# Value products of two attention tiles in one run, and the first reloaded keys apart from their values

### What is the reference?

```python
# prompt, per head: compressed blocks, selected blocks (all causal at 512 tokens), window of 512
p_c = masked_softmax(q @ kc.T * sc, c_end <= qpos);  o_c = p_c @ vc
p_s = masked_softmax(q @ ks.T * sc, causal);         o_s = p_s @ vs
p_w = masked_softmax(q @ kw.T * sc, causal);         o_w = p_w @ vw
o = g0 * o_c + g1 * o_s + g2 * o_w
# decode, per sequence n of 8: the same over 4096 cached tokens (32 pages of 128, read by a
# page table) and a cached window of 512; 16 of 65 blocks are kept by the scores of p_c
```

### What was edited?

1. The value products of a wide tile (even number) and of the narrow one after it are computed together, at the step that the narrow one had before; the steps of wide tiles have none. `PTb` becomes four places, two of 2x512 and two of 2x256 columns, in the same 3,072 columns.
2. The seven pages of sequence 0 in the last unit are scored two a step from its first step (2, 2, 2, 1), and not one a step.
3. For sequence 1, keys and values are loaded in separate transfers: the keys of six pages, the values of four, the keys of the last two, the values of the last four. Its scores wait for the keys alone. The places (`k_homes`, `v_homes`) and the waits for them are reordered.

```diff
--- before.py
+++ after.py
@@ -1616,7 +1616,7 @@
         best, best2, cstat = take_ring(8), take_ring(8), take_ring(2)
         assert ring_at[0] <= 2 * KT * CHUNK
         ring_at[0] = 2 * KT * CHUNK
-        PTb = take_ring(3 * 2 * TP).rearrange("p (s h n) -> p s h n", s=3, h=2)
+        PTb_ = take_ring(3 * 2 * TP)
         pmask = take_ring(TP + 4 * NC_P)
         causal4, pcmp_add = pmask[:, 0:TP], pmask[:, TP:]
         gates5 = gates.rearrange("p t (g r c) -> p t g r c", g=G, r=R)
@@ -1635,6 +1635,19 @@
         def heads_of(i):
             return (0, 1) if is_tile[i] else (0,)
 
+        def PTb(i, h):
+            wide = TP if tile_no[i] % 2 == 0 else TP // 2
+            o = tile_no[i] % 4 // 2 * 3 * TP + tile_no[i] % 2 * 2 * TP + h * wide
+            return PTb_[:, o:o + wide]
+
+        def values_of(i):
+            if not 3 <= i < U + 3:
+                return []
+            j = i - 3
+            if not is_tile[j]:
+                return [j]
+            return [j - 1, j] if tile_no[j] % 2 else []
+
         in_pm = sem("in_prompt_masks")
         pe_a, act_a, dve_a = sem("pe_attn"), sem("act_attn"), sem("dve_attn")
         def values_first(i):
@@ -1646,9 +1659,9 @@
                 names += [("s", i)]
             if 2 <= i < U + 2:
                 turns = [("t", i - 2, h) for h in heads_of(i - 2)]
-                names += [("pv", i - 3)] + turns if values_first(i) else turns
-            if i >= 3 and not values_first(i):
-                names += [("pv", i - 3)]
+                names += [("pv", j) for j in values_of(i)] + turns if values_first(i) else turns
+            if not values_first(i):
+                names += [("pv", j) for j in values_of(i)]
         PE3 = Order(names)
         names = ["cexp0"]
         for i in range(U + 2):
@@ -1794,7 +1807,7 @@
                     for g2 in range(2):
                         o = br * KVW + (u // 4) * P + g2 * DH
                         last = pe.matmul(ps[g2 * DH:g2 * DH + DH, OB, t * P:t * P + P], vv[:, n, o:o + DH],
-                                         PTb[:, tile_no[i] % 3, g2, n * P:n * P + P], start=False,
+                                         PTb(i, g2)[:, n * P:n * P + P], start=False,
                                          stop=(br == 1 and n == t), skip_group_check=True)
             last.then_inc(pe_a, PE3.one(("pv", i)))
 
@@ -1814,9 +1827,9 @@
             s = (t + 1) * P
             for h in range(2):
                 act.wait_ge(pe_a, PE3[("t", i, h)])
-                if tile_no[i] >= 3:
-                    act.wait_ge(pe_a, PE3[("pv", max(j for j in range(i) if is_tile[j] and tile_no[j] == tile_no[i] - 3))])
-                act.activation(PTb[:, tile_no[i] % 3, h, 0:s], ps[:, TB + h, 0:s], ACT.Copy).then_inc(act_a, AC3.one(("e", i, h)))
+                if tile_no[i] >= 4:
+                    act.wait_ge(pe_a, PE3[("pv", max(j for j in range(i) if is_tile[j] and tile_no[j] == tile_no[i] - 4))])
+                act.activation(PTb(i, h)[:, 0:s], ps[:, TB + h, 0:s], ACT.Copy).then_inc(act_a, AC3.one(("e", i, h)))
 
         def prompt_max(dve, i):
             b, t = tile_no[i] % 4, steps[i][1]
@@ -2136,8 +2149,8 @@
         page_homes = halves(cring_slots)
         z0, z1, c0, c1, s0, s1, s2, s3 = page_homes
         vv0, vv1 = halves([vv_[:, 0:SLOT]])
-        k_homes = ring[0:4] + [vv0, vv1, c0, s0]
-        v_homes = [ring[5], ring[6], ring[7], ring[9], LAST_KEYS, z0, z1, c1] + [ring[8], ring[10], ring[11], ring[4], s1, s2, HEAD_KEYS, s3]
+        k_homes = [ring[5], ring[6], ring[0], ring[1]] + [vv0, vv1, c0, s0]
+        v_homes = [ring[8], ring[7], ring[2], ring[3], LAST_KEYS, z0, z1, c1] + [ring[9], ring[10], ring[4], ring[11], s1, s2, HEAD_KEYS, s3]
         first_k, first_v = page_homes + [ring[4]], page_homes + [HEAD_KEYS]
         PTr = ph_[:, 0:3 * TP].rearrange("p (s n) -> p s n", s=3)
         top[0] = mark_end
@@ -2158,7 +2171,7 @@
             for h in range(2):
                 v_count[h][values_sem(n, i)] += 32 if i < NG else 16 * h
                 v_total[h, n, i] = v_count[h][values_sem(n, i)]
-                if n and i < NG:
+                if n > 1 and i < NG:
                     continue
                 k_count[h][keys_sem(n, i)] += 32 if i < NG else 16 * (1 - h)
                 k_total[h, n, i] = k_count[h][keys_sem(n, i)]
@@ -2186,8 +2199,12 @@
                 eng.wait_ge(pe_c, PC_["pool", NB - 1, NG // 2 + i // 2])
             elif n == 0:
                 eng.wait_ge(pe_a, PE3["t", 3 * SU, 0])
+            elif at == 0:
+                eng.wait_ge(pe_a, PE3["t", U - SU, 0])
+            elif at == 1:
+                eng.wait_ge(pe_a, PE3["pv", U - SU])
             elif at < 4:
-                eng.wait_ge(pe_a, PE3["t", tile_step[at - 4], 1])
+                eng.wait_ge(pe_a, PE3["t", tile_step[at - 6], 1])
             elif at < 6:
                 eng.wait_ge(pe_a, PE3["pv", U - 1])
             elif at < KR:
@@ -2202,16 +2219,14 @@
                 eng.wait_ge(scored, i + 1)
             elif n == 0:
                 eng.wait_ge(pe_a, PE3["s", 4 * SU - 1])
-            elif at < 4:
-                eng.wait_ge(pe_a, PE3["t", tile_step[at - 4], 1])
-                if at == 2:
+            elif at == 10:
+                eng.wait_ge(scored, NG + 1)
+            elif at <= 4 or 8 <= at <= 11:
+                eng.wait_ge(pe_a, PE3["pv", U - 1])
+                if at == 1:
                     eng.wait_ge(dve_c, DC_["sel", NB - 1])
-            elif at == 4 or 8 <= at < 11:
-                eng.wait_ge(pe_a, PE3["pv", U - 1])
-                if at == 10:
+                if at == 11:
                     eng.wait_ge(dve_a, DV3["m", U - 1, 1])
-            elif at == 11:
-                eng.wait_ge(scored, NG + 1)
             elif at == 14:
                 eng.wait_ge(valued, NJ)
             elif at < KS:
@@ -2242,6 +2257,20 @@
                     lo = (2 * half + j) * KVW
                     eng.dma_start(values_home(n, i)[:, lo:lo + KVW], page_of(ids[2 * d + j])[:, KVW:2 * KVW])\
                         .then_inc(v_in[half][values_sem(n, i)], 16)
+
+        def load_apart(eng, half, part):
+
+            if part == 0:
+                for pair in range(3):
+                    load_keys(eng, half, 1, pair)
+            elif part == 1:
+                for pair in range(2):
+                    load_values(eng, half, 1, pair)
+            elif part == 2:
+                load_keys(eng, half, 1, 3)
+            else:
+                for pair in range(2, 4):
+                    load_values(eng, half, 1, pair)
 
         def load_kv(eng, half, n, pair):
             ids = page_ids(eng, 0, ((n * (NG // 2) + pair) * 2 + half) * GP)
@@ -2264,6 +2293,9 @@
             wait_values_home(pool, n, NG)
             pool.dma_start(values_home(n, NG), v["win_kv"][n, :, HALF:2 * HALF]).then_inc(v_in[1][values_sem(n, NG)], 16)
 
+        def inside_of(i):
+            return [x for x in range(INSIDE) if U - SU + x // 2 == i]
+
         def scores_bank(n, i):
             return i % 2 if n == 0 and i < INSIDE else 2 + i % 2
 
@@ -2271,7 +2303,7 @@
 
             if i < NG:
                 for h in range(2):
-                    if n:
+                    if n > 1:
                         pe.wait_ge(v_in[h][values_sem(n, i)], v_total[h, n, i])
                     else:
                         pe.wait_ge(k_in[h][keys_sem(n, i)], k_total[h, n, i])
@@ -2316,9 +2348,9 @@
         def pe_values(pe, n, at):
             j = JS[at]
             pe.wait_ge(copied, n * NJ + at + 1)
-            if n == 0 and j < NG:
+            if n <= 1 and j < NG:
                 for h in range(2):
-                    pe.wait_ge(v_in[h][values_sem(0, j)], v_total[h, 0, j])
+                    pe.wait_ge(v_in[h][values_sem(n, j)], v_total[h, n, j])
             if j == NG:
                 pe.wait_ge(v_in[1][values_sem(n, NG)], v_total[1, n, NG])
             if at == 0:
@@ -2485,7 +2517,10 @@
                 load_values(sp, 0, 0, pair)
             for n in range(1, NB):
                 for pair in range(NG // 2):
-                    load_kv(sp, 0, n, pair)
+                    if n == 1:
+                        load_apart(sp, 0, pair)
+                    else:
+                        load_kv(sp, 0, n, pair)
                 load_window_keys(sp, n)
                 sp.wait_ge(tile_done, n)
                 sp.dma_start(rows_all, v["out_tiles"][n]).then_inc(tile_in, 16)
@@ -2514,7 +2549,10 @@
                 load_values(pool, 1, 0, pair)
             for n in range(1, NB):
                 for pair in range(NG // 2):
-                    load_kv(pool, 1, n, pair)
+                    if n == 1:
+                        load_apart(pool, 1, pair)
+                    else:
+                        load_kv(pool, 1, n, pair)
                 load_window_values(pool, n)
             pool.wait_ge(win_out, 32 * NB)
 
@@ -2526,8 +2564,9 @@
             for i in range(U + 3):
```

(18 more changed lines are left out.)

### What does the profiler show before the change?

The page is one execution under the profiler, slowest core; times in us unless marked ns, Lnnn a source line. Parts: engine busy times, 40 slices in busy tenths (PEclk is TensorE's granted clock), DMA queues, the critical chain, the costliest instruction groups (busy, mean ns, idle before and its releaser), DMA issues.

```text
span 1217.5 us, 25231 instructions
## 1 busy us (share of the span) xinstructions
PE 1160.9 (95%) x9077; PEld 740.8 (61%) x9077; DVE 487.7 (40%) x1500; ACT 424.7 (35%) x1079; POOL 206.2 (17%) x347
## 2 busy tenths in 40 slices
PE   3899999999989999999999999999999979999995
PEld 1677774666767757567777656655555434445552
DVE  1544032345441430202300666656667623433345
ACT  3322113233221321010110465666666434444442
POOL 0000000000000011112211222222223344433400
PEclk8899999999999999999989999999999999999998
DMA  9654435303036112225035756776676499999972
GB/s 378 288 208 173 159 134 203 139 1 139 1 155 214 69 69 74 74 74 194 8 107 181 274 200 227 272 273 225 241 259 219 139 357 357 356 356 353 355 260 79
DMA packets 97015, 238.76 MB, mean 196 GB/s; under 512 B 12794, under 2 KB 50812, under 8 KB 92540
## 3 DMA queue, kind: packets, MB, share of 16 engines
q1 hardware_dynamic: 73468, 164.95, 38.0%
q0 software_dynamic: 23424, 72.21, 17.0%
HBM read 227.57 MB, written 17.05 MB: 201 GB/s over the span
## 4 chain that ended last, share of the span: by engine, by line
PE 88%; DMA 6%; DVE 3%; SPq 1%; issue 1%; ACT 1%; DVEq 1%; ACTq 0%
PE ps L412 28%; PE ps L423 7%; PE ps L1252 5%; PE ps L2292 5%; PE ps L1892 5%; PE ps L2441 4%; PE ps L1756 4%; DMA wring<-in_weights 3%; PE ps L1796 3%; PE ps L1779 3%; PE ps L2332 3%; PE ps L2313 3%; DMA wring<-in_win_kv 1%; PE ps L1577 1%; PE ps L1928 1%; PE ps L394 1%
## 5 line engine op out<-in xcount | busy, mean ns | idle before, releaser
L412 PE MATMUL ps<-arena,wring 128*128 128x288 f32 x1408 | 364.0, 416 | 2.2 <-DMA wring<-in_weights 2.2
L412 PEld LDWEIGHTS ps<-arena,wring 128*128 128x128 f32 x1408 | 267.4, 193 | 85.9 <-issue 14.2
L1736 POOL DMA_DIRECT2D arena<-in_cmp_pages x128 | 71.4, 558 | 237.7 <-PE ps L1899 135.7
L423 PE MATMUL ps<-wring,arena 128*128 128x512 f32 x192 | 90.1, 604 | 0.0
L1827 DVE CUSTOM_DVE_ANT_0 wring<-ps,wring 128x128 f32<-128x128 f32 (+3 forms) x128 | 57.6, 488 | 72.0 <-PE ps L1756 71.7
L2378 DVE CUSTOM_DVE_ANT_1 arena<-ps,small 128x512 f32<-128x512 f32 x64 | 44.3, 693 | 97.1 <-PE ps L2292 97.1
L1819 ACT ACTIVATE wring<-ps 128x128 f32<-128x128 f32 (+3 forms) x128 | 49.1, 435 | 84.2 <-PE ps L1779 84.1
L1805 ACT ACTIVATE wring<-wring,arena 128x128 f32<-128x128 f32 (+3 forms) x128 | 70.6, 559 | 4.0 <-DVE arena L1827 4.0
L2354 ACT ACTIVATE arena<-arena 128x512 f32<-128x512 f32 (+1 forms) x88 | 56.9, 648 | 40.6 <-DVE arena L2394 40.6
L2365 ACT ACTIVATE arena<-ps 128x512 f32<-128x512 f32 x72 | 43.0, 597 | 80.7 <-PE ps L2313 80.7
L1892 PE MATMUL ps<-arena 128*32 128x256 f32 x1024 | 68.2, 382 | 0.0
(11 more groups left out here) (391 smaller groups left out, 1622.7 us busy)
## 6 DMA issues: line engine op xcount, KB each, us to landing
wring<-in_weights SPq DMA_DIRECT2D x27, 2048.0 KB, 10.5
arena<-in_cmp_pages SPq DMA_DIRECT2D x128, 256.0 KB, 4.8
arena<-in_cmp_pages POOLq DMA_DIRECT2D x128, 256.0 KB, 5.8
wring<-in_kv_pages SPq DMA_DIRECT2D x56, 256.0 KB, 7.7
wring<-in_kv_pages POOLq DMA_DIRECT2D x56, 256.0 KB, 7.0
arena<-in_kv_pages POOLq DMA_DIRECT2D x56, 256.0 KB, 7.1
arena<-in_kv_pages SPq DMA_DIRECT2D x56, 256.0 KB, 11.4
out_win_k_out<-in_win_kv SPq DMA_DIRECT2D x8, 512.0 KB, 12.1
```

The source lines that it names most:

```text
L412: last = pe.matmul(out[:, 0:HT], w[:, k, ct * P:ct * P + P], moving[k][:, half * HT:half * HT + HT], start=(k == 0), stop=(k == KT - 1))
L423: last = pe.matmul(main, tokens, w[:, k, :], start=(k == 0), stop=(k == KT - 1))
L1736: eng.dma_start(cring[page_slot(q)][:, 2 * half + j, :], v["cmp_pages"][bass.ds(ids[2 * d + j], 1)] .rearrange("o p c -> (o p) c")).then_i ...
```

### What were the times without the change?

| | us |
|---|---|
| median of 3 runs | 1221.73 (1216.88 to 1222.3) |
| the profiled execution | 1219.12 |
| its span | 1217.5 |
| TensorE busy | 1160.9 (95%) |
| VectorE busy | 487.7 (40%) |
| ScalarE busy | 424.7 (35%) |
| GpSimd busy | 206.2 (17%) |

### Faster or slower?

The edit cost 0.55% of the run time.

The changed kernel takes 1227.96 us (median of 20 runs, 1223.41 to 1233.99) against 1219.86 us (20 runs, 1216.76 to 1225.54): the ratio is 1.0055, 95% interval 1.0041 to 1.0069. By this ratio it is slower by 6.7 us (the two medians lie 8.1 us apart), where no change was forecast. Its profiled execution took 1230.21 us, 11 us more than the profiled one of before, so the profile shows a long one of its runs.

The account below looks back on a forecast made before the run. TensorE was taken to bound the prompt, and the wait for sequence 1's window keys the stretch after it. A prompt within some 2 us of before and 2 to 3 us gained past it gave 1219 us, range 1211 to 1226.

Parts of the forecast that it names:

- the bytes ahead of them stay the same: Past the prompt: the bytes queued before sequence 1's window keys, last in their queue and 17.68 us in landing, would not change.
- keys apart and smaller transfers: Past the prompt: earlier scoring by TensorE and smaller transfers perhaps sharing the queues better, together 2 to 3 us of gain.
- TensorE would score earlier and then wait longer for the window: Past the prompt: with keys apart TensorE scores sequence 1 sooner, but waits longer for its window keys; no separate size given.
- from sequence 1 on nothing changes: Decode from sequence 1 on: TensorE paces itself, busy 168.23 of 170 us, so no change there.
- The prompt: Prompt, bound by TensorE: joined runs save 2.4 us, new waits for VectorE cost 2.4 to 4.8; within some 2 us of before.
- Joined runs: Prompt units: a pair in one run saves about 0.15 us; two pairs in 8 units give 2.4 us.
- waits for VectorE's maxima: Prompt units: TensorE waits 0.3 us or so for row maxima, once or twice a unit, 2.4 to 4.8 us in all.
- The way to the slower side: Prompt: four exposed 0.3 us waits a unit, 9.6 us against 2.4 saved, no gain behind; 1229 us; chance of slower 0.15.

### Why was the prediction wrong?

**The main cause.** The change cuts each load of decode sequence 1 into two transfers and reads the page numbers twice, once for the keys and once for the values; each reading stops a queue's issuing for 1.4 us. With only the loads put apart the kernel takes 1226.3 us (ratio 1.0056) and the DMA moves 272 GB/s, not 347, between 970 and 1000 us. With the same loads, order and places but the numbers read once it takes 1222.63 us (1.0018), and the kernel before with nothing but two transfers a page and second readings takes 1227.09 us (1.0055). On GpSimd's queue 32 transfers of 0.58 us and 8 readings of 1.37 us make 29.5 us, in which both queues hand out 64 x 128 KB = 8.4 MB, or 284 GB/s; an issue that slow cannot fill a DMA that moved 347 to 357 before. By this sum it takes both, the transfers and the readings: two transfers a page alone, with 4 readings, make 24 us or 349 GB/s, and ran at 344 GB/s and 1220.62 us (ratio 0.9989). Second readings with whole transfers were not run; 16 transfers of 0.71 us and 8 readings would make 22.3 us, an estimate, which would still feed the DMA.

**The step that failed.** The prediction took the stretch past the prompt as bound by the bytes ahead of sequence 1's window keys ("the bytes ahead of them stay the same"), gave keys apart and smaller transfers 2 to 3 us of gain, and let nothing change from sequence 1 on. The bytes were the same; their rate was not. The long landing time of the window keys, 17.68 us, was rightly read as a full queue, but it was not asked how far the queue's issuing was ahead, though the diff doubles the reading of page numbers and the transfers. With the loads apart alone the kernel lost 6.8 us, where 2 to 3 us of gain stood: that term had the wrong sign. In the two profiles the gain itself came to nothing (46.82 us before and 46.92 after from the end of the prompt to the second tile of the output product, output tile 1), and the loss fell where nothing was forecast, between output tiles 1 and 2, the stretch in which decode sequence 1 is turned and multiplied by its values: 27.88 us before, 34.63 after.

**That TensorE would score earlier and then wait longer for the window** was right: the change has one wait of 9.19 us there. Not seen was what follows: the granted clock fell to 0.50, 1.2 GHz, after TensorE had stood idle from 998.5 to 1007.65 us, and the sixteen matmuls of output tile 1 took 9.12 us where they had taken 7.13. This part came with the keys loaded first, also without the second readings: with the numbers read once the wait is 9.63 us and the tile takes 8.77, while with second readings in the former order it takes 7.48. It may be what is left of the loss when the numbers are read once, 2.2 us by the times; that is not shown.

**That from sequence 1 on nothing changes** failed for one sequence: sequence 2's loads are issued only after sequence 1's, so a late queue is still late one sequence on; its last keys made TensorE wait 0.57 and 2.53 us. With the numbers read once there is no such wait, and output tiles 1 and 2 lie 29.51 us apart. From output tile 2 on both kernels keep 27.9 to 28.2 us a sequence.

**The prompt** was judged about right. Joined runs save 0.09 to 0.16 us in three of the four pairs of a unit (two were forecast), and waits for VectorE's maxima and normalising cost about 0.8 us at two places, so a full unit is 0.39 us longer. The first and the last unit are not, so the paired products alone add 1.8 us from the first tile's scores to the first output product (274.05 against 272.22), where 0 to 2.4 us net were forecast. The scores two a step, priced at nothing, add 0.9 us more there (274.97). In the times, with the paired products alone the kernel takes 1223.63 us (ratio 1.0012, 0.9989 to 1.0036), with the scores two a step as well 1222.37 us (1.0017, 0.9995 to 1.0039). That this part costs anything is read from the traces; the times alone don't show it.

**The way to the slower side** that was named, four exposed waits a unit and 7 us, has about the right size by chance: two places wait, not four, and the loss lies elsewhere.

The Trainium skill, Perfetto Trace Analysis, section What "DMA-bound" means, lists among the bounds of a DMA-bound kernel the issuing engine's sequencer, seen as a track solid with DMA slices, and asks for larger descriptors. The trace agrees that the sequencer was the bound, but its track was not solid: 45% of the chain was issuing, 23% the reading of page numbers and 22% time between instructions. Larger descriptors were not tried: the kernel with two transfers a page moves as many packets as the one before (9,008 and 9,015 between 960 and 1010 us), only in more transfers.

### What carries over to other kernels?

Before a load is split, add up what the issuing engine does for it: transfers times issue time plus every reading of an address or a page number, and hold the bytes over that sum against the rate that the DMA reaches. If the sum is the slower one, reorder only what can be reordered without reading the numbers again; keeping them in registers gave back 4.6 of 6.8 us here, by two ratios that are each known to 0.2 or 0.25%. A load that lands late behind a full queue and one that lands late behind a thin one look alike in a list of waits; the landing time (17.7 against 7.2 us) and the GB/s of the stretch tell them apart.

### What did the runs show of the hardware?

Reading four page numbers into registers took five instructions of SyncE, one of 0.30 and four of 0.15 us, and with the gaps 1.4 us, as long as the issue of two and a half transfers of 128 KB on its queue (0.33 us and a gap of 0.19 each). On GpSimd the same pause was 1.36 to 1.44 us, and a transfer took 0.58 us with 128 KB and 0.71 us with 256 KB in two parts. Halving the transfers' size left the rate at 344 GB/s (347 before); with the halved transfers, eight pauses more, four on each queue, took it to 277. After 9.2 us without a matmul TensorE's granted clock stood at 0.50 (1.2 GHz), and sixteen matmuls that take 7.13 us at 1.00 took 9.12 us while it rose again.
